# Attention stage of a transformer block in a new order on all engines, each tile's scores in banks of its own, and the row scale taken from the transposed input

## The chip, the cores and the metric

The kernel runs on the 8 cores of one Trainium2 chip. Every core computes 256 of the 2048 tokens (two tiles of 128), with no exchange between cores; the 64 tokens ahead of its own ("halo") it computes again, for keys and values alone. The metric is the device time in microseconds of the slowest core.

## The reference, cut to what matters

```python
h = rms_norm(x, norm_mix_pre)                    # row scale rsqrt(mean(x*x) + eps)
z = h @ w_in                                     # q 512 | k 128 | v 128 | u 512 | v' 512 columns
q, k = apply_rope(q), apply_rope(k)              # t1*c - t2*s, t2*c + t1*s
a_out = window_sink_attention(q, k, v, sinks)    # 8 heads, 2 key heads; chunk of 64 reads itself and the one before
g = gelu(z[..., o3:])
s_out = u * (W_s @ layer_norm(v') + b)           # spatial gating, blocks of 128
mix = concat(rms_norm(a_out), rms_norm(s_out)) @ w_out
x = x + rms_norm(mix, norm_mix_post)
x = x + rms_norm(swiglu(rms_norm(x, norm_ffn_pre)), norm_ffn_post)
```

All data is float32. Before the first token the mask is a large negative number, which the kernel adds as a bias to the scores of the first half of tile 0 (it is zero on all cores but the first).

## The kernel before, in words

Each engine has an instruction list written out by hand, with semaphores between the lists; nothing is reordered by a scheduler. A float32 product is made of three matmuls (lines 796 to 798): ScalarE rounds a weight piece of 128x1024 to `w_hi` (`split_hi`), VectorE forms the rest `w_lo = w_raw - w_hi` (`split_lo`), and the same is done to the activations. 90 pieces of weights stream through a ring of 12 slots in the order in which TensorE uses them: two pieces for k and v (`kv`, loaded in four halves), four for q (`Q0`..), four for the gating input v' (`V0`..), four for u (`U0`..), eight of `w_out` (`WO0`..), then gate and up (`FF0`..) and down. SyncE issues all loads, in one queue.

TensorE's list is the backbone. It warms up with 19 transposes of an identity, then goes through the stages kv (banks Z and KH), q (bank pair S34), v' (V56), u (Z01), out (MIX: S34 for tile 0, Z01 for tile 1), gate and up, down. One k-step of a stage is six matmuls of 512 columns. Between k-steps the attention's small jobs stand: `turn_k` and `turn_q` (transposes of the rotated k and q), `scores`, `turn_probs`, `weighted` (probabilities by values), `turn_mix` (transposes of the normed attention (0) or gating (1) output), `spatial`. Banks: the scores of both tiles go to S34, one after the other, and the transposed probabilities overwrite them there.

What feeds them: the row scale `rstdx` comes from three ScalarE squares of 128x1024 over the token-major input (`stats_x`, two own tiles and the halo, loaded for it), and GpSimd's power. ScalarE scales the values by it (`values`), VectorE forms the two rotation products from it (`rope_products`), GpSimd adds them (`rotate_k` L277, `rotate_q` L283), TensorE transposes. VectorE copies the transposed keys (`keys`), adds the bias and takes the maxima (`maxima`), and after the exponentials of ScalarE (`exps`) copies, normalises and scales (`probs_copy`, `attended`, `mix_A`). The sequences of these calls at the ends of the engines' functions set the order.

## Time and profile before

| | |
|---|---|
| three timed runs, us | 285.51, 286.25 (median), 287.09 |
| the profiled execution, us | 285.36, of which the slowest core's span is 283.2 |
| spans of cores 0 to 7, us | 282.9, 282.4, 282.1, 282.0, 282.2, 282.8, 281.7, 283.2 |
| busy, core 7 | TensorE 95%, its weight loads 79%, VectorE 59%, ScalarE 50%, GpSimd 8% |
| VectorE busy tenths, core 7, 40 slices | 0762798888888856455654664556545299520222 |
| granted TensorE clock, core 7, 40 slices | 9599999999999999999999999999999999999998 |
| share of DMA engines busy, core 7, 40 slices | 6999999952363564845836648457475965600011 |
| chain of waits, core 7 | TensorE 76%, DMA 6%, ScalarE 4%, VectorE 4%, SyncE's queue 4%, GpSimd 3% |

A slice is 7.1 us. The span runs from the first to the last instruction of a core; the profiled execution's time is 2.2 us more than the longest span. A busy TensorE overlaps consecutive matmuls, so the pace of a stage is read from start to start: 48 matmuls of 512 columns take 10.9 us. The chain of waits is followed back from the last instruction.

### The profile page before, as it was taken

Reading aid. Unit: us, or ns where it says so; the run is one execution under the profiler, and the core shown is the slowest. Engines: PE = TensorE matmul, PEld = TensorE weight load, DVE = VectorE, ACT = ScalarE, POOL = GpSimd, SP = SyncE. Lnnn points to the kernel's source line nnn. Section 1 sums busy time; section 2 is a strip of 40 time slices with the busy share of each in tenths; the row PEclk is TensorE's granted clock in tenths of the full one; section 3 lists DMA queues with packets and bytes.
Section 4 is the critical chain, followed back from the end, with each engine's and each line's share of the span. In section 5 each row is a group of like instructions: output and inputs, shape, how many; then the busy total and the mean of one; then the engine's idle time right before and its main releaser. Section 6 shows DMA issues by size and latency. Waiting matters only on the chain.

```text
span 283.2 us, 3529 instructions; the slowest of 8 cores (281.7 to 283.2 us)
## 1 busy us (share of the span) xinstructions
PE 269.3 (95%) x1370; PEld 223.6 (79%) x1370; DVE 166.7 (59%) x223; ACT 142.7 (50%) x235; POOL 22.3 (8%) x44
## 2 busy tenths in 40 slices
PE   5699989999999999999999999999999999999992
PEld 5698858877887888888888888888888888888881
DVE  0762798888888856455654664556545299520222
ACT  2856755894675694355344543554445196410100
POOL 1000360113311120000000000000000000000101
PEclk9599999999999999999999999999999999999998
DMA  6999999952363564845836648457475965600011
GB/s 116 332 317 325 308 327 315 338 172 74 98 201 130 167 182 161 249 113 190 238 133 223 156 175 260 95 208 219 153 223 171 275 193 181 218 1 0 2 74 74
DMA packets 16576, 52.30 MB, mean 185 GB/s; under 512 B 2352, under 2 KB 3504, under 8 KB 16560
## 3 DMA queue, kind: packets, MB, share of 16 engines
q1 hardware_dynamic: 16416, 52.07, 59.5%
q8 instruction: 11, 0.18, 0.2%
q10 hardware_dynamic: 144, 0.01, 0.1%
q14 instruction: 5, 0.04, 0.1%
HBM read 51.02 MB, written 1.05 MB: 184 GB/s over the span
## 4 chain that ended last, share of the span: by engine, by line
PE 76%; DMA 6%; ACT 4%; DVE 4%; SPq 4%; POOL 3%; issue 1%; DVEq 0%; POOLq 0%; ACTq 0%
PE S L798 11%; PE S L796 11%; PE S L797 11%; PE V L796 8%; PE V L798 8%; PE V L797 8%; DMA w_raw<-weights 6%; PE Z L798 5%; PE Z L796 5%; PE Z L797 5%; POOL qrot L283 2%; SPq L216 1%; ACT probs L376 1%; DVE ropeB L562 1%; PE KH L972 1%
## 5 line engine op out<-in xcount | busy, mean ns | idle before, releaser
L549 DVE TENSOR_TENSOR w_lo<-w_raw,w_hi 128x1024 fp32r<-128x1024 f32 x78 | 93.2, 1235 | 23.4 <-ACT w_hi L346 23.4
L346 ACT ACTIVATE w_hi<-w_raw 128x1024 fp32r<-128x1024 f32 x78 | 78.3, 1053 | 10.7 <-DMA w_raw<-weights 10.7
L796 PE MATMUL V<-w_hi,h2T_hi 128*128 128x512 f32 x96 | 38.2, 398 | 0.7 <-DVE h2T_lo L680 0.7
L798 PE MATMUL V<-w_hi,h2T_lo 128*128 128x512 f32 x96 | 37.5, 391 | 0.0
L797 PE MATMUL V<-w_lo,h2T_hi 128*128 128x512 f32 x96 | 37.4, 389 | 0.0
L796 PE MATMUL S<-w_hi,h2T_hi 128*128 128x512 f32 x80 | 31.6, 395 | 0.0
L798 PE MATMUL S<-w_hi,h2T_lo 128*128 128x512 f32 x80 | 31.2, 390 | 0.0
L797 PE MATMUL S<-w_lo,h2T_hi 128*128 128x512 f32 x80 | 31.2, 390 | 0.0
L796 PEld LDWEIGHTS V<-w_hi,h2T_hi 128*128 128x128 f32 x96 | 18.0, 188 | 4.9 <-issue 1.1
L798 PEld LDWEIGHTS V<-w_hi,h2T_lo 128*128 128x128 f32 x96 | 18.0, 188 | 3.9
L437 ACT ACTIVATE sil<-V,rstdy 128x256 f32<-128x256 f32 x12 | 5.7, 476 | 30.4 <-PE V L798 30.4
L797 PEld LDWEIGHTS V<-w_lo,h2T_hi 128*128 128x128 f32 x96 | 18.0, 188 | 3.6
L437 ACT ACTIVATE sil<-S,rstdy 128x256 f32<-128x256 f32 x10 | 4.8, 475 | 30.3 <-PE S L798 30.3
L692 DVE SCALAR_TENSOR_TENSOR act<-V,rstdy,sil 128x256 f32<-128x256 f32 x12 | 5.8, 484 | 21.6 <-ACT sil L437 21.6
L798 PEld LDWEIGHTS S<-w_hi,h2T_lo 128*128 128x128 f32 x80 | 15.0, 188 | 3.2
L797 PEld LDWEIGHTS S<-w_lo,h2T_hi 128*128 128x128 f32 x80 | 15.0, 188 | 3.0
L796 PEld LDWEIGHTS S<-w_hi,h2T_hi 128*128 128x128 f32 x80 | 15.0, 188 | 3.0
L796 PE MATMUL Z<-w_hi,actT_hi 128*128 128x512 f32 x44 | 17.2, 391 | 0.0
L692 DVE SCALAR_TENSOR_TENSOR act<-S,rstdy,sil 128x256 f32<-128x256 f32 x10 | 4.8, 484 | 20.9 <-ACT sil L437 20.9
L798 PE MATMUL Z<-w_hi,actT_lo 128*128 128x512 f32 x44 | 17.1, 389 | 0.0
L797 PE MATMUL Z<-w_lo,actT_hi 128*128 128x512 f32 x44 | 17.1, 389 | 0.0
L798 PE MATMUL S<-w_hi,actT_lo 128*128 128x512 f32 x44 | 17.1, 389 | 0.0
(191 smaller groups left out, 472.5 us busy)
## 6 DMA issues: line engine op xcount, KB each, us to landing
w_raw<-weights SPq DMA_DIRECT2D x86, 512.0 KB, 6.0
xT<-xt SPq DMA_DIRECT2D x8, 160.0 KB, 7.5
w_raw<-weights SPq DMA_DIRECT2D x4, 256.0 KB, 7.5
xtok<-x_tok SPq DMA_DIRECT2D x2, 512.0 KB, 13.3
out<-y SPq DMA_DIRECT2D x4, 256.0 KB, 2.1
xtok_halo<-x_tok SPq DMA_DIRECT2D x1, 512.0 KB, 15.3
postm<-post_mix SPq DMA_DIRECT2D x1, 512.0 KB, 10.5
postf<-post_ffn SPq DMA_DIRECT2D x1, 512.0 KB, 13.0
```

What stands on the lines that cost most here:

```text
L216: e.dma_start(xT[:, k, :], xt[:, k, :]).then_inc(xT_in[k], 16)
L283: e.tensor_tensor(qrot[t][:, :].rearrange("p (i kv d) -> p kv i d", kv=KVH, d=HD), ropeA[:, 0:AW].rearrange(qv, kv=KVH, d=HD), ropeB[:, 0: ...
L346: ins = e.activation(w_hi[s][:, :], w_raw[s][:, :], ACT.Copy)
L376: ins = e.activation(probs[:, chunk(h)], S34[:, h // PAIRS, chunk(h % PAIRS)], ACT.Exp, bias=mneg[t][:, h:h + 1], scale=HD ** -0.5, accum_ ...
L437: e.activation(sil[t][:, :], FF[n % 4][:, 0:GW], ACT.Silu, scale=rstdy[:, t:t + 1]).then_inc(sil_done, 1)
L549: e.tensor_tensor(w_lo[s][:, :], w_raw[s][:, :], w_hi[s][:, :].bitcast(F32), ALU.subtract).then_inc(w_split, 1)
L562: ins = e.scalar_tensor_tensor(out=rb[:, :, a, :], in0=zz[:, :, 1 - a, :], scalar=r, in1=c[:, :, 32 + 32 * a:64 + 32 * a].to_broadcast([P, ...
L692: e.scalar_tensor_tensor(out=act[t][:, :], in0=FF[n % 4][:, GW:2 * GW], scalar=rstdy[:, t:t + 1], in1=sil[t][:, :], op0=ALU.mult, op1=ALU. ...
L796: e.matmul(out_ap, lhi, rhi, start=start, stop=False)
L797: e.matmul(out_ap, lhi, rlo, start=False, stop=False)
L798: return e.matmul(out_ap, llo, rhi, start=False, stop=stop)
L972: ins = e.transpose(TURN[g % 2][:, j * TOK + t * P:j * TOK + (t + 1) * P], act[t][:, chunk(j)], ident[:, :])
```

## The change

- **Row scale.** The halo's token-major load, `stats_x`, and the separate load of the gains go away. ScalarE squares each of the eight 128x320 pieces of the transposed input (`square_x`), VectorE adds them up (`add_x`, seven sums), TensorE sums over the partitions by three one-column matmuls after the fourth k-step of the q stage (`sum_x`), VectorE takes the mean (`mean_x`), GpSimd the power.
- **Loads.** The gains and the first two pieces of the transposed input are one load (`x_first`, 128x664), the other six are three loads of 128x640; each stands ahead of a half of the kv weights. The token-major input comes after four pieces of `w_out`. ScalarE now rounds both first input pieces ahead of the first weights.
- **Rotation.** The sums move from GpSimd to VectorE, directly behind their products.
- **Keys and bias.** The copies of the keys and the bias move from VectorE to ScalarE (`keys`, `mask_ahead`). The sink's negative is made once (`negate_sinks`), which shortens the chain from maximum to exponential by one operation; the sink's exponential comes after the others.
- **Banks.** The scores and transposed probabilities of tile 0 are in Z01, those of tile 1 in S34, and each tile has its own `probs`. Gate and up start in S34 in place of V56; down uses Z01 and V56.
- **Order.** All attention jobs come earlier in TensorE's list, and the out stage is reordered; the remainders of the normed input are signalled one 128-column piece at a time.

TensorE around `turn_k`, before: KH is the bank of the transposed keys, krot the rotated keys, V the v' stage, w_hi_56 its second piece.

```order
L797 MATMUL V<-w_lo_80,hx_hi 128x512
L798 MATMUL V<-w_hi_56,hx_lo 128x512
L830 MATMUL KH<-ident,krot_121 128x128
L830 MATMUL KH<-ident,krot_122 128x128
L830 MATMUL KH<-ident,krot_123 128x128
L796 MATMUL V<-w_hi_56,hx_hi 128x512
L797 MATMUL V<-w_lo_80,hx_hi 128x512
```

The same place of the changed kernel (S with w_hi_54 is the last piece of the q stage, V with w_hi_55 the first of v'):

```order
L864 MATMUL S<-w_lo_78,hx_hi 128x512
L865 MATMUL S<-w_hi_54,hx_lo 128x512
L896 MATMUL KH<-ident,krot_123 128x128
L896 MATMUL KH<-ident,krot_124 128x128
L896 MATMUL KH<-ident,krot_125 128x128
L863 MATMUL V<-w_hi_55,hx_hi 128x512
L864 MATMUL V<-w_lo_79,hx_hi 128x512
```

The transposes of the keys move three k-steps ahead, to the seam of the q and v' stages.

VectorE at the rotation of q, before (ropeA and ropeB are the products, w_lo_81 the remainder of V2, kT and kA the copies of the keys):

```order
L556 SCALAR_TENSOR_TENSOR ropeA<-S,rstdx,cs 128x512
L562 SCALAR_TENSOR_TENSOR ropeB<-S,rstdx,cs 128x8x32 x2
L549 TENSOR_TENSOR w_lo_81<-w_raw_69,w_hi_57 128x1024
L582 COPY kT<-KH 128x384
L583 COPY kA_125<-KH 128x64
L584 COPY kA_125<-KH 128x64
L556 SCALAR_TENSOR_TENSOR ropeA<-S,rstdx,cs 128x512
L562 SCALAR_TENSOR_TENSOR ropeB<-S,rstdx,cs 128x8x32 x2
```

And of the changed kernel (qrot is the rotated q):

```order
L594 SCALAR_TENSOR_TENSOR ropeA<-S,rstdx,cs 128x512
L600 SCALAR_TENSOR_TENSOR ropeB<-S,rstdx,cs 128x8x32 x2
L632 TENSOR_TENSOR qrot_121<-ropeA,ropeB 128x2x4x64
L587 TENSOR_TENSOR w_lo_81<-w_raw_69,w_hi_57 128x1024
L594 SCALAR_TENSOR_TENSOR ropeA<-S,rstdx,cs 128x512
L600 SCALAR_TENSOR_TENSOR ropeB<-S,rstdx,cs 128x8x32 x2
L632 TENSOR_TENSOR qrot_122<-ropeA,ropeB 128x2x4x64
```

The sums have come into the list, and the copies of the keys are gone from it.

VectorE in the out stage, before (sB is the gating output, w_lo_81 and w_lo_82 the last two pieces of `w_out`, mixT_lo from KH the remainder for tile 0's second half):

```order
L646 SCALAR_TENSOR_TENSOR sB_114<-V,sgub,gu_112 128x128 x4
L653 TENSOR_SCALAR sB_113<-sB_113,rsB 128x512
L545 SCALAR_TENSOR_TENSOR w_lo_81<-w_raw_69,gain,w_hi_57 128x1024
L653 TENSOR_SCALAR sB_114<-sB_114,rsB 128x512
L657 TENSOR_TENSOR mixT_lo_103<-KH,mixT_hi_101 128x512
L545 SCALAR_TENSOR_TENSOR w_lo_82<-w_raw_70,gain,w_hi_58 128x1024
L657 TENSOR_TENSOR mixT_lo_104<-T,mixT_hi_102 128x512
```

And of the changed kernel:

```order
L697 SCALAR_TENSOR_TENSOR sB_116<-V,sgub,gu_114 128x128 x4
L583 SCALAR_TENSOR_TENSOR w_lo_78<-w_raw_66,xfirst,w_hi_54 128x1024
L708 TENSOR_TENSOR mixT_lo_106<-T,mixT_hi_104 128x512
L704 TENSOR_SCALAR sB_115<-sB_115,rsB 128x512
L704 TENSOR_SCALAR sB_116<-sB_116,rsB 128x512
L583 SCALAR_TENSOR_TENSOR w_lo_79<-w_raw_67,xfirst,w_hi_55 128x1024
L583 SCALAR_TENSOR_TENSOR w_lo_80<-w_raw_68,xfirst,w_hi_56 128x1024
L583 SCALAR_TENSOR_TENSOR w_lo_81<-w_raw_69,xfirst,w_hi_57 128x1024
L583 SCALAR_TENSOR_TENSOR w_lo_82<-w_raw_70,xfirst,w_hi_58 128x1024
L708 TENSOR_TENSOR mixT_lo_105<-KH,mixT_hi_103 128x512
```

Four remainders of `w_out` now stand between the gating output and `mixT_lo` of tile 0.

The diff, cut to its core:

```diff
@@ loads (SyncE)
             for h in range(4):
+                load_x(h)
                 load_kv(h)
-                load_xT(2 * h)
-                load_xT(2 * h + 1)
             for p in range(Q0, V0):
                 load_piece(p)
-            for t in (0, 1, HALO):
+            e.dma_start(cs[:, :, :], rope).then_inc(cs_in, 16)
...
+            for p in range(WO0, WO0 + 4):
+                load_piece(p)
+            for t in range(TILES):
                 e.dma_start(xtok[t][:, :], x_tok[t, :, :]).then_inc(xtok_in[t], 16)
@@ ScalarE
+            def square_x(k):
+                e.wait_ge(xT_in[k // 2], 16)
...
+                e.activation(sq[k % 4][:, :], xT(k), ACT.Square).then_inc(sq_done, 1)
+            def keys():
+                e.wait_ge(k_full, 1)
+                e.activation(kT[:, :], KH[:, 0:3 * P], ACT.Copy)
+                e.activation(kA1[:, 0:CH], KH[:, P:P + CH], ACT.Copy)
+                e.activation(kA1[:, CH:P], KH[:, CH:P], ACT.Copy).then_inc(k_done, 1)
+            def mask_ahead():
...
+                e.activation(ahead, ahead, ACT.Identity, bias=bias[0:CH, 0:1]).then_inc(masked, 1)
-            for h in range(4):
-                kv_hi(h)
-                x_hi(2 * h)
-                x_hi(2 * h + 1)
...
+            x_hi(0)
+            x_hi(1)
+            kv_hi(0)
+            square_x(0)
...
+            split_hi(V0 + 1)
             values()
...
@@ VectorE
+            def add_x(k):
+                e.wait_ge(sq_done, k + 1)
...
+                e.tensor_tensor(xsum[:, :], (xsum if k > 1 else sq[0])[:, :], sq[k % 4][:, :],
+                                ALU.add).then_inc(xsum_done, 1)
+            def mean_x():
+                e.wait_ge(ssx_full, 1)
+                e.tensor_scalar(msx[:, :], T7[:, 0:3], 1.0 / D, EPS, ALU.mult, ALU.add).then_inc(msx_done, 1)
@@ TensorE
+            def sum_x():
+                e.wait_ge(xsum_done, KD - 1)
+                for t in range(3):
+                    ins = e.matmul(T7[:, t:t + 1], xsum[:, X_OF[t]], ones[:, :], start=True, stop=True)
+                ins.then_inc(ssx_full, 1)
...
                 z_step(q_banks, Q0, HALF, range(TILES), k)
+                if k == 3:
+                    sum_x()
+            turn_k()
...
             for k in range(KD):
                 z_step(v_banks, V0, HALF, range(TILES), k)
+                if k == 1:
+                    turn_q(0)
                 if k == 2:
-                    turn_k()
+                    scores(0)
                 if k == 3:
-                    turn_q(0)
+                    turn_q(1)
                 if k == 4:
-                    scores(0)
-                    turn_q(1)
+                    scores(1)
+                if k == 6:
+                    turn_probs(0)
+            weighted(0)
...
                 z_step(u_banks, U0, HALF, range(TILES), k)
-                if k == 1:
-                    turn_probs(0)
+                if k == 0:
+                    turn_probs(1)
                 if k == 2:
-                    weighted(0)
-                    scores(1)
-                if k == 5:
+                    weighted(1)
                     turn_mix(0, 0)
-                    turn_probs(1)
-                if k == 6:
-                    weighted(1)
-            out_upper(0, range(0, 2))
+            turn_mix(0, 1)
             spatial(0)
             spatial(1)
-            out_upper(0, range(2, 3), lambda: turn_mix(0, 1))
-            out_upper(0, range(3, 4))
-            out_upper(1, range(0, 2))
+            out_upper(0, range(0, 4))
+            out_upper(1, range(0, 1))
             turn_mix(1, 0)
-            out_upper(1, range(2, 4))
             turn_mix(1, 1)
+            out_upper(1, range(1, 3))
             for c in range(KD // 2, KD):
                 out_lower(0, 0, c)
             for c in range(KD // 2, KD):
                 out_lower(0, 1, c)
+            out_upper(1, range(3, 4))
...
-            gate_up(0, 0, range(0, 5))
+            gate_up(0, 0, range(0, 6))
             turn_h2(1, 0)
             turn_h2(1, 1)
-            gate_up(0, 0, range(5, KD))
+            gate_up(0, 0, range(6, KD))
```

## Rows read from the trace of the kernel before

The stretches are those of core 7, the slowest, unless a group says otherwise. Z, S, V, T stand for the banks Z01, S34, V56, T7; L796 to L798 are the three matmuls of a product.

**Rows 1.** TensorE's waits, core 7: engine, line, releaser: total us, times, longest.

```profile
PE Z L796 <- DVE hx_lo L530: 4.1, 1, 4.1
...
PE T L838 <- POOL qrot L283: 1.4, 2, 0.8
...
PE S L864 <- ACT probs L376: 0.4, 1, 0.4
...
PE T L897 <- DVE aO L625: 0.4, 1, 0.4
...
PE V L796 <- DVE h2T_lo L680: 0.7, 1, 0.7
```

**Rows 2.** Timeline of TensorE, core 7: start us, duration, engine, line, operation.

```profile
9.54 0.58 PE L796 MATMUL Z<-w_hi,hx_hi 128*128 128x256 f32 x1 [4.08 <-DVE hx_lo L530]
...
20.74 0.40 PE L796 MATMUL S<-w_hi,hx_hi 128*128 128x512 f32 x1
...
31.65 0.39 PE L796 MATMUL V<-w_hi,hx_hi 128*128 128x512 f32 x1
...
38.16 0.66 PE L838 MATMUL T<-ident,qrot 128*128 128x128 f32 x4 [0.54 <-POOL qrot L283]
...
66.83 1.95 PE L887 MATMUL V<-vn,sgu_w 128*128 128x128 f32 x16
...
91.45 0.47 PE L796 MATMUL V<-w_hi,h2T_hi 128*128 128x512 f32 x1 [0.66 <-DVE h2T_lo L680]
```

**Rows 3.** Windows, core 7: busy times by engine, then granted clock, DMA share, GB/s.

```profile
9.00:10.00 1.00, 0.46 (x2) 0.46 (x3) 0.95 (x2) 0.91 (x3) 0.00 (x0) 0.50 0.94 273
...
16.00:18.00 2.00, 2.00 (x19) 2.00 (x19) 0.43 (x1) 1.06 (x1) 0.00 (x0) 1.00 1.06 307
```

**Rows 4.** Timeline of ScalarE, core 7: its first two pieces of work, and the first of the values.

```profile
7.48 0.63 ACT L336 ACTIVATE w_hi<-w_raw 128x512 fp32r<-128x512 f32 x1 [4.82 <-DMA gain<-gains]
...
8.34 1.01 ACT L331 ACTIVATE hx_hi<-xT,gain 128x320 fp32r<-128x320 f32 x2 [0.23 <-DMA xT<-xt]
...
29.09 0.35 ACT L362 ACTIVATE vB<-Z,rstdx 128x128 f32<-128x128 f32 x1
```

**Rows 5.** DMA issues by line: KB each, median us to landing.

```profile
xT<-xt SPq DMA_DIRECT2D x8, 160.0 KB, 7.5
```

**Rows 6.** TensorE's waits on core 6, whose span is the shortest.

```profile
PE Z L796 <- DVE hx_lo L530: 2.2, 2, 1.3
...
PE V L796 <- DVE w_lo L549: 1.2, 2, 0.8
```

**Rows 7.** Timeline of VectorE, core 7.

```profile
30.73 0.35 DVE L556 SCALAR_TENSOR_TENSOR ropeA<-Z,rstdx,cs 128x128 f32<-128x128 f32 x1 [0.29 <-ACT vA L362]
...
32.66 1.22 DVE L549 TENSOR_TENSOR w_lo<-w_raw,w_hi 128x1024 fp32r<-128x1024 f32 x1
...
34.31 0.75 DVE L556 SCALAR_TENSOR_TENSOR ropeA<-S,rstdx,cs 128x512 f32<-128x512 f32 x1 [0.43 <-POOL krot L277]
...
34.98 0.87 DVE L562 SCALAR_TENSOR_TENSOR ropeB<-S,rstdx,cs 128x256 f32<-128x256 f32 x2
...
56.75 2.48 DVE L545 SCALAR_TENSOR_TENSOR w_lo<-w_raw,gain,w_hi 128x1024 fp32r<-128x1024 f32 x2
...
61.51 0.69 DVE L629 BATCH_NORM_STATS2 st<-gv 128x6 f32<-128x512 f32 x1 [0.28 <-ACT gv L393]
...
63.15 0.68 DVE L657 TENSOR_TENSOR mixT_lo<-KH,mixT_hi 128x512 fp32r<-128x512 f32 x1
...
69.29 0.49 DVE L625 TENSOR_SCALAR aO<-aO,rsA 128x512 f32<-128x512 f32 x1 [0.71 <-POOL rsA L262]
...
71.76 2.15 DVE L646 SCALAR_TENSOR_TENSOR sB<-V,sgub,gu 128x128 f32<-128x128 f32 x8
```

**Rows 8.** Timeline of GpSimd, core 7.

```profile
27.96 0.87 POOL L262 TENSOR_TENSOR rstdx<-msx,mhalf 128x3 f32<-128x3 f32 x1
...
35.92 2.19 POOL L283 TENSOR_TENSOR qrot<-ropeA,ropeB 128x512 f32<-128x512 f32 x1 [1.72 <-DVE ropeB L562]
```

More of the change, by code:

```diff
@@ new lines, in _ @@
+            for p in range(V0, U0):
+                load_piece(p)
+            for dst, src in ((sinkb, sinks), (bias, halo_bias), (sgub, sgu_bt)):
+                e.dma_start(dst[:, :], src).then_inc(consts_in, 16)
+            for p in range(U0, WO0):
+                load_piece(p)
+            for dst, src in ((lng, ln_g), (lnb, ln_b)):
+                e.dma_start(dst[:, :], src).then_inc(norms_in, 16)
+            e.dma_start(sgu_w[:, :, :], sgu_wt).then_inc(norms_in, 16)
+            for p in range(WO0, WO0 + 4):
+                load_piece(p)
@@ L461, in _ @@
-            for t in (0, 1, HALO):
-                stats_x(t)
+            x_hi(0)
+            x_hi(1)
+            kv_hi(0)
+            square_x(0)
+            x_hi(2)
+            x_hi(3)
+            kv_hi(1)
+            square_x(1)
+            x_hi(4)
+            x_hi(5)
+            kv_hi(2)
+            square_x(2)
+            square_x(3)
+            x_hi(6)
+            x_hi(7)
+            kv_hi(3)
+            square_x(4)
+            split_hi(Q0)
+            square_x(5)
+            split_hi(Q0 + 1)
@@ L463, in _ @@
+            square_x(6)
+            square_x(7)
+            split_hi(Q0 + 2)
+            split_hi(Q0 + 3)
             split_hi(V0)
+            split_hi(V0 + 1)
             values()
-            for p in range(V0 + 1, U0):
-                split_hi(p)
+            split_hi(V0 + 2)
+            keys()
             queries(0)
-            for p in range(U0, WO0):
-                split_hi(p)
+            mask_ahead()
+            split_hi(V0 + 3)
             queries(1)
+            split_hi(U0)
@@ L708, in store_ready @@
                                        in1=xtok[t][:, half(a)], op0=ALU.mult, op1=ALU.add).then_inc(y_done, 1)
-            e.wait_ge(gains_in, 16)
-            for h in range(4):
-                kv_lo(h)
-                x_lo(2 * h)
-                x_lo(2 * h + 1)
-            for p in range(Q0, V0):
-                split_lo(p)
+            x_lo(0)
+            kv_lo(0)
+            x_lo(1)
+            x_lo(2)
+            x_lo(3)
+            kv_lo(1)
+            add_x(1)
+            x_lo(4)
+            x_lo(5)
+            kv_lo(2)
+            add_x(2)
+            add_x(3)
+            x_lo(6)
+            x_lo(7)
+            kv_lo(3)
+            split_lo(Q0)
+            add_x(4)
+            split_lo(Q0 + 1)
+            add_x(5)
+            split_lo(Q0 + 2)
+            add_x(6)
+            add_x(7)
+            split_lo(Q0 + 3)
+            mean_x()
             split_lo(V0)
@@ L822, in z_step @@
                         ins.then_inc(z_done, 1)
-                if k % per == per - 1:
+                if last and k % per == per - 1:
                     piece_used(p, ins)
@@ L1098 @@
     shared = {
-        "weights": np.concatenate([pieces(w) for w in streamed]),
-        "gains": np.concatenate([cols(norm_mix_pre), cols(norm_out_attn, norm_out_sgu), cols(norm_ffn_pre)],
-                                axis=1),
+        "weights": np.concatenate([pieces(w) for w in streamed[1:]]),
+        "kv_weights": streamed[0].reshape(4, 2, P, 2 * KVW).transpose(0, 2, 1, 3).reshape(4, P, 4 * KVW),
         "post_mix": bcast(norm_mix_post), "post_ffn": bcast(norm_ffn_post),
```

289 lines of the change are left out of this document (145 added, 144 removed).

## The prediction

> **What bounds the kernel now.** I read the busy table and the granted clock first, then TensorE's waits, then its timeline by stages, then the lists of the other engines where TensorE waits for them. TensorE is busy for 95% of the span; from its first weight product at 9.54 [rows 2] it hardly stops. So only three things can be gained: the start, the time at the lower clock, and the gaps in the attention stage. The waits of core 7 show them [rows 1]: 4.1 us for the first input, 1.4 for the rotated q in two waits, 0.4 for the probabilities, 0.4 for the normed attention output, 0.7 for the remainder of the normed input. The last four are 2.9 us together. The clock: from 9 to 15 us it is 0.50, the 1.2 GHz level, after an idle stretch of 4.1 us, and 1.00 from 16 us on [rows 3]. At 1.00 a kv matmul of 256 columns takes a little over half of the 0.227 us of one with 512 (10.9 us for 48), 0.12, so the 72 of the stage would take 8.6; they took 20.74 - 9.54 = 11.2 [rows 2]: 2.6 us go to the clock. Everything behind 91.45, two thirds of the time, keeps its instructions, only in other banks, and I count it at nothing; its cover is TensorE's own work.
>
> The sums stand against the profiled execution, 285.36 us (span 283.2 and 2.2 around it). It is 0.89 below the median of the runs, 286.25, to which I add the difference.
>
> **The start.** Before, ScalarE began when the gains landed (7.48 after 4.82 us of waiting) and needed the first input at 8.34 [rows 4]; TensorE started 1.2 us later, at 9.54. Now the gains don't gate any more, but the first load holds two input pieces and 332 KB, and the kv half behind it 256 KB: 588 KB against 416 KB before. At the 0.33 MB per us that the loads reach later (rows 3 have 307 GB/s from 16 us on) that is 0.5 us more. Also, two input pieces are rounded ahead of the weights, one of them new there: 0.5 us (two take 1.01 [rows 4]). Against that stand the gains' gate, and that TensorE then finds the second k-step ready. Part of a later start is given back where the clock returns at the same moment. The eight squares add ScalarE work of 8 x 0.5 = 4 us in place of three squares and their reads (3.8 us by the same engine's pace), four of them ahead of the last kv weights: at the low clock, with 1.9 us per k-step, TensorE does not notice; at the full clock (1.1 us per k-step) ScalarE needs 2 x 0.5 + 0.6 + 0.5 = 2.1 us for two k-steps against TensorE's 2.2, just enough. Bounds: on core 6 the longest wait for the first input was 1.3 us against 4.1 [rows 6], so if core 7's loads land like that, 2.8 us can go and the clock's 2.6 with it; if larger loads only land later, +0.9, or much more if the clock stays low (last rival). I take 0, nearest to the landings, which stay at 7.5 us from issue whether a load has 160 KB [rows 5] or 256.
>
> The Trainium skill, TensorE: Matmul & The Clock Gate, "What's actually happening", says that the throttled state is the default and activity releases it. By that rule a stretch of idling ahead of the first product keeps costing its 2.6 us as long as the input comes late, and the trace agrees (0.50 behind the idle stretch).
>
> **The waits that go.** The rotated q: GpSimd's sum takes 2.19 us [rows 8]. On VectorE it is one two-input operation of 128x512, nearest row 0.68 [rows 7], so the chain from products to transpose is 1.5 us shorter, while VectorE has 2 x 0.65 + 3 x 0.25 = 2.1 us more; the keys' copies (512 columns in all) and the bias (512) leave it, at 0.68 each and a little for the splitting in three. Sum on VectorE: about +0.5 us. But TensorE now asks two k-steps (2.7 us) earlier, so I check against q0, the start of the q stage. A k-step is (31.65 - 20.74)/8 = 1.36 us [rows 2]. `sum_x` comes at q0 + 5.5; three one-column matmuls with their weight loads, which no row shows: I take 0.35 (their nearest row is three transposes' 0.49 with its tail), bounds 0.1 and 0.8. Mean at 6.2, power 0.87 [rows 8] to 7.1, the first two value copies 2 x 0.36 [rows 4] to 7.9; the products of k took 1.93 for three (30.73 to 32.66 [rows 7]), with three sums 2.8: keys rotated at 10.7. TensorE transposes them at 11.3: no wait, 0.5 us spare. Then V1's remainder 1.15, q's products 1.55 (34.31 to 35.85 [rows 7]), sum 0.65: q of tile 0 at q0 + 14.2, against `turn_q(0)` at 11.3 + 0.35 + 2.7 = 14.4. For tile 1: 14.2 + 3.35 = 17.5 against 18.7. The chain holds with 0.2 us to spare; the 1.4 us go.
>
> A rule speaks against this: GPSIMD Engine Reference in the Trainium skill, section 3.1, measures a two-input sum on GpSimd at 1.96 times VectorE's. By it the sum would take 2.19/1.96 = 1.1 us, and the first transpose would wait 0.3 us. VectorE's row of this size has 0.68, so I keep 0.65.
>
> Probabilities and output: tile 1's scores don't wait for tile 0's copies any more, as they have their own banks. Exponentials of tile 0 end 0.9 us, those of tile 1 about 1.2 us ahead of their transposes; `turn_mix(0,1)` stands at q0 + 41.2, its input is ready at 38.9. So 0.4 and 0.4 go. The remainder of the normed input: eight operations took 2.16 us, 0.27 each, and TensorE needed four; with one it can start 0.8 us sooner than 91.45, more than the gap of 0.66 [rows 2]: 0.7 goes. The second half of the rows' input keeps its chain (remainders, gains, sum) while TensorE comes 0.4 us earlier relative to it and does one k-step more (0.7) first: about 0.2 us of waiting comes in its place.
>
> **What comes instead.** Behind the second `weighted`, VectorE has no idle time left up to tile 0's `mixT_lo`: 0.61 for the output, 2 x 1.64 statistics (61.51 to 63.15), 0.60, 0.40 (the row of 0.49 with its overlap), 2 x 0.67, three remainders of `w_out` at 1.20 (two in 2.48), the gate 2.15, 1.20, 0.60, 2 x 0.40, four more remainders 4.8, and 0.6: 20.0 us [rows 7], and 0.2 to 1.0 us of waits for the second GELU and for GpSimd's scale. TensorE in the same stretch: 0.44 + 5 x 1.36 + 0.44 + 1.75 (spatial, 66.83 to the next product [rows 2]) + 4 x 1.39 + 1.39 + 0.88 + 2 x 1.39 = 20.0. Then `out_lower` waits for `mixT_lo`, behind four remainders in VectorE's list. I take 0.5 us, bounds 0 and 2 (every operation of this stretch 5% longer gives 1 more).
>
> ScalarE gains the copies of the keys and the bias, some 1.5 us; they lie beside v' products. Its queue has all weight pieces early: the 1.5 MB of token-major input no longer stand ahead of V0. On core 6, which starts sooner, TensorE waited 1.2 us for V0's remainder [rows 6]; that goes there too, but core 6 is not the one that counts. Banks, GpSimd's shorter list and SyncE's fewer issues: nothing, with no wait on them in that stretch.
>
> **Sum.** 0 (start) - 1.4 - 0.4 - 0.4 - 0.7 + 0.35 (`sum_x`) + 0.2 + 0.5 = -1.85; the gaps that TensorE's timeline itself shows are 0.1 smaller than the waits: -1.75. Profiled 283.6, median 284.5 us.
>
> **Rivals.** *VectorE becomes the bound.* The chain from mean to transposes has 0.2 to 0.5 us to spare and the out stage none; with operations a little longer the stalls are 2 us and cancel the gain: 286.25 - 2.9 + 0.35 + 0.2 + 2 = 285.9. For it: VectorE's busy share is 8 tenths in the slices from 42 to 99 us (the table). Against it: it starts on the keys at q0 + 7.9 = 28.6 in place of 30.73 [rows 7], and its list grows by 0.5 only. Chance 0.27.
>
> *The start improves too.* Half of what core 7 lost against core 6 and half the clock's 2.6: -1.4 - 1.3 = -2.7 at best, of which I take 1.7, with the waits' -1.75: 282.8. For it: fewer, longer loads and no gate by the gains. Against: more bytes ahead. Chance 0.20.
>
> *The start becomes worse and the clock stays low.* First load lands late, three ScalarE operations stand ahead of the first weights, and TensorE, starting at about 10.4, runs the whole kv stage at 1.2 GHz: 72 x 256 columns / 1.2 GHz = 15.4 us instead of 11.2, +4.1 rounded down, and +0.9: 286.25 - 1.75 + 5.0 = 289.5. It decides against the change from +3.2 us in the start on. For it, as mechanism, the rule on the clock above. Against: by 16 us the kv stage had left the low clock [rows 3]. Chance 0.08.
>
> **Chances.** My forecast has 0.45, its own range 283.7 to 285.3. Half a per cent is 1.4 us, about what a measurement of this kernel can tell from no change. Faster, below 284.8: three quarters of the forecast (0.34), the better start (0.20) and a bit of the first rival: 0.55. Same: the rest of the forecast and most of the first rival, 0.35. Slower: the last rival and 0.02: 0.10. The range for 8 of 10 goes from the better start to a first rival with 2 us more stall than the gain: 282.4 to 286.8.
>
> **What would show it.** Right: no wait of `turn_q` for qrot, VectorE's sum near 0.65 us, gate and up starting about 70.7 - 1.8 = 68.9 us after the first q product, a wait of `out_lower` for `mixT_lo` of 0.2 to 1 us. Wrong: a first product of core 7 later than 10.5 or earlier than 8.5, a clock back later than 16, waits for krot or `w_lo` in the v' stage, or a `mixT_lo` wait beyond 1.5 us.

## The result, and the profile after

The changed kernel takes 283.32 us (median of its runs) beside 285.51 us for the kernel before on the same chip. The ratio of the two is 0.9897, with a 95% interval of 0.9868 to 0.9927: about 1.0% or 2.9 us faster, which is above the half per cent that can be told from no change. Runs of 300 us and more occurred for both kernels, with the clock of one die low; they are left out of every ratio here, and where a median below holds them, the ratio is the number to read. The profiled executions differ by about the same amount: 285.36 us before, 282.35 us after.

The forecast was 284.5 us, faster. The time lies in the range, on the side of the second rival (the start improves too, 282.8 us). How it came about differs from the working in several steps, and the experiments are about those.

The page of the changed kernel (its slowest core, 6) begins with the busy time of each engine:

```profile
PE 269.0 (96%) x1376; PEld 222.4 (79%) x1376; DVE 168.8 (60%) x231; ACT 143.2 (51%) x241; POOL 15.4 (5%) x39
```

TensorE has gone from 95% to 96% and GpSimd from 8% to 5%; the shares of VectorE and ScalarE are within one point of what they were. What moved is found only core by core and stage by stage.

First, TensorE's waits on core 7 of the changed kernel (engine, tile and line, releaser: total us, times, longest), the answer to [rows 1].

```profile
PE Z L863 <- DVE w_lo L575: 2.6, 3, 1.8
PE T L1054 <- POOL ident L275: 1.5, 1, 1.5
PE S L863 <- DVE mixT_lo L708: 0.8, 1, 0.8
PE KH L896 <- DVE krot L623: 0.4, 1, 0.4
```

The waits for qrot, probs, aO and h2T_lo are gone. Two have come: 0.8 us for `mixT_lo`, which was forecast, and 0.4 us for `krot`, which was not. In place of the one wait of 4.1 us for the first input stand 2.6 us in three waits for remainders of the kv weights.

Next TensorE's timeline on the same core (start, duration, engine, line, operation, idle time ahead of it and what ended it), the answer to [rows 2].

```profile
7.40 0.36 PE L863 MATMUL Z<-w_hi,hx_hi 128*128 128x256 f32 x1 [1.76 <-DVE w_lo L575]
...
17.85 0.50 PE L863 MATMUL S<-w_hi,hx_hi 128*128 128x512 f32 x1
...
23.47 0.72 PE L902 MATMUL T<-ones,xsum 128*128 128x1 f32 x6
24.05 0.48 PE L863 MATMUL S<-w_hi,hx_hi 128*128 128x512 f32 x1
...
30.19 0.55 PE L896 MATMUL KH<-ident,krot 128*128 128x128 f32 x3 [0.42 <-DVE krot L623]
30.49 0.48 PE L863 MATMUL V<-w_hi,hx_hi 128*128 128x512 f32 x1
...
33.49 0.66 PE L910 MATMUL T<-ident,qrot 128*128 128x128 f32 x4
...
74.75 0.50 PE L863 MATMUL S<-w_hi,mixT_hi 128*128 128x512 f32 x1 [0.84 <-DVE mixT_lo L708]
...
88.08 0.47 PE L863 MATMUL S<-w_hi,h2T_hi 128*128 128x512 f32 x1
```

The same three marks as in [rows 2]: q starts at 17.85 us in place of 20.74, gate/up at 88.08 in place of 91.45, and between the two lie 70.2 us in place of 70.7. Core 7 was the slowest before; the slowest core of the changed kernel (6) has q at 18.03 and gate/up at 88.14. Behind gate/up both kernels take the same, some 192 us. So of the 3.4 us that gate/up comes earlier on core 7, 2.9 are the start, which I had put at 0, and only 0.5 lie between q and gate/up, where I had put all of 1.8. Two of the signs of being wrong that the prediction names are there: core 7's first product at 7.40 us, earlier than 8.5, and a wait for krot.

Read alone, this says "the start did it". The experiments show that this reading is too short.

### The profile page after: what moved, and what is told of

It is laid out like the page before. It is cut to its first block, busy times and chain, and to the rows that moved or that the text cites. A ratio compares the mean times of both kernels' runs of the same rounds, so it can differ in the third digit from the quotient of the medians.

```text
span 280.1 us, 3551 instructions; the slowest of 8 cores (279.2 to 280.1 us)
## 1 busy us (share of the span) xinstructions
PE 269.0 (96%) x1376; PEld 222.4 (79%) x1376; DVE 168.8 (60%) x231; ACT 143.2 (51%) x241; POOL 15.4 (5%) x39
## 4 chain that ended last, share of the span: by engine, by line
PE 85%; DVE 4%; DMA 3%; ACT 2%; POOL 2%; issue 1%; SPq 1%; DVEq 0%; POOLq 0%; ACTq 0%
PE V L863 12%; PE V L865 11%; PE V L864 11%; PE S L863 9%; PE S L865 9%; PE S L864 9%; PE Z L863 6%; PE Z L865 6%; PE Z L864 6%; DMA xrest<-x_rest 3%; DVE w_lo L583 2%; PE KH L1037 1%; PE T L1037 1%; ACT w_hi L350 1%; PE T L942 1%
## 5 line engine op out<-in xcount | busy, mean ns | idle before, releaser
L863 PE MATMUL S<-w_hi,h2T_hi 128*128 128x512 f32 x96 | 38.1, 397 | 0.0
L865 PE MATMUL S<-w_hi,h2T_lo 128*128 128x512 f32 x96 | 37.5, 390 | 0.0
L864 PE MATMUL S<-w_lo,h2T_hi 128*128 128x512 f32 x96 | 37.4, 390 | 0.0
L863 PE MATMUL V<-w_hi,h2T_hi 128*128 128x512 f32 x80 | 31.7, 396 | 0.0
L865 PE MATMUL V<-w_hi,h2T_lo 128*128 128x512 f32 x80 | 31.2, 390 | 0.0
L864 PE MATMUL V<-w_lo,h2T_hi 128*128 128x512 f32 x80 | 31.1, 389 | 0.0
L863 PEld LDWEIGHTS S<-w_hi,h2T_hi 128*128 128x128 f32 x96 | 18.0, 188 | 4.0 <-issue 0.3
L864 PEld LDWEIGHTS S<-w_lo,h2T_hi 128*128 128x128 f32 x96 | 18.1, 188 | 3.5
L863 PE MATMUL V<-w_hi,actT_hi 128*128 128x512 f32 x44 | 17.1, 389 | 0.0
L865 PE MATMUL V<-w_hi,actT_lo 128*128 128x512 f32 x44 | 17.1, 389 | 0.0
```

What stands on the lines that cost most here:

```text
L863: e.matmul(out_ap, lhi, rhi, start=start, stop=False)
L864: e.matmul(out_ap, lhi, rlo, start=False, stop=False)
L865: return e.matmul(out_ap, llo, rhi, start=False, stop=stop)
```

## The experiments

Each kernel was timed in five rounds against the kernel before. "The stage sum" is the time from the first q product to the first gate/up product on TensorE.

**Two at the start.** The changed kernel with the old first loads (new lines are +):

```
- load_x(h); load_kv(h)                     # gains + 2 pieces of x in one load, then kv
+ load_kv(h); load_xT(2*h); load_xT(2*h+1)  # gains by a DMA of their own
- x_hi, x_hi, kv_hi    (the same at the x_lo, kv_lo)
+ kv_hi, x_hi, x_hi
```

> The changed kernel with the first loads of the kernel before: gains apart on ScalarE's queue, eight loads of 160 KB for xT, kv first at the loads and at both splits. The attention order, the row scale and all else stay changed. Theory S (the gain is the start on the slowest core, 2.7 us of q's start, plus 0.5 us behind it): the slowest core's q starts near 20.7 us again and its gate/up at 20.7 + 70.2 = 90.9 us, the time is 2.5 us over the changed kernel's, 285.8 us, ratio to before 0.998. Rival A (the gain is the reordered attention stage and the start of one execution is chance): 283.3 us, ratio 0.990, the start differing from core to core but not in the median time.

Measured: 283.96 us, ratio 0.9945 (0.9926 to 0.9965). q started at 16.98 to 20.20 us over the cores (17.15 to 18.08 in the changed kernel), gate/up at up to 90.30, stage sum 70.0 to 70.2 as before the edit (69.4 on core 2, which had no wait for krot). Between the two theories: the old loads make some cores late, and they cost about half of the gain, not all of it.

The mirror of it, the kernel before with the new first loads and nothing else:

> The kernel before with the first loads of the changed one alone: gains inside the first load of 332 KB, three loads of 320 KB for the rest of xT, x ahead of kv at the loads and both splits; the token-major x still comes ahead of V0, the row scale and the attention stage are as before. Theory S with its cap (cores that began q at 17.1 to 17.7 us reached gate/up at 90.0 to 90.3 us, not at 88, since V0 lies behind 1.5 MB of token-major x): q at 17.7 to 18.1 us on all cores, gate/up near 90.2 us, so 1.2 us off the slowest core's 91.45: 284.3 us, ratio 0.996. Without the cap it would be 2.7 us: 282.8 us, ratio 0.990. Rival A: 285.5 us, ratio 1.000.

Measured: 285.18 us, ratio 0.9989 (0.9972 to 1.0005). Nothing that can be told from no change, although q started at 17.26 to 18.35 us on all cores: theory S misses, also with its cap. What ate it is in TensorE's waits on core 1 of this kernel:

```profile
PE V L806 <- DVE w_lo L557: 2.0, 2, 1.6
```

and in ScalarE's timeline ahead of it:

```profile
22.69 1.06 ACT L364 ACTIVATE squares<-xtok 128x1024 bf16<-128x1024 f32 x1 [1.75 <-DMA xtok<-x_tok]
...
27.58 1.06 ACT L357 ACTIVATE w_hi<-w_raw 128x1024 fp32r<-128x1024 f32 x1 [1.14 <-DMA w_raw<-weights]
```

The second row is V0's rounding: ScalarE is free at 26.4 us and waits for V0 to land. Three loads of 512 KB of token-major x stand ahead of it on the queue. Its remainder is then ready at 29.9 us, however early q began, and TensorE, ready for v' at 28.3, waits 1.6 us. On this core gate/up starts at 90.89 us, on core 2 even at 91.52.

**Which part of the start.** The changed kernel with the gains alone taken out of the first load (`e.dma_start(gainb, gains)` on ScalarE's queue):

> The changed kernel with the 12 KB of gains as a DMA of their own on ScalarE's queue again, the loads of x and kv as in the changed kernel. If it is the gains that held ScalarE (4.82 us of waiting at w_hi in the kernel before), its first hx_hi falls from 3.7 us back to 6 to 7.5 us on some cores, q starts up to 2.7 us later there and the time is 1 to 2.5 us over the changed kernel's: 284.3 to 285.8 us. If it is the size and the order of the x loads, it is the changed kernel's time, 283.3 us, within 0.5 us.

Measured: 282.90 us, ratio 0.9911 (0.9891 to 0.9932): the changed kernel's. On core 7 ScalarE's first work then began at 5.29 us against 4.68; that the gains landed 0.6 us later makes no difference that the times can tell. In the kernel before ScalarE waited 4.82 us "for the gains", but the first input was there only at 8.34 us, with 0.23 us of waiting for it [rows 4]: without the gains' gate the start would have hung on that load.

The kernel before with 36 in place of 19 transposes as warm-up (`for _ in range(36)`), so that the clock stays up:

> The kernel before with 36 transposes of ident in place of 19 ahead of the first product, so that TensorE is busy until about 9.0 us and the clock doesn't fall in the kv stage. If the granted clock of 0.50 is what made q late on the slowest cores (kv stage 11.2 us there, 8.6 at full clock), q starts at 17.7 to 18.2 us on all cores; with the cap by V0's remainder gate/up starts near 90.2 us and the time is 1.2 us less, 284.3 us, ratio 0.996. If the stage goes by its input, which lands until some 14 us, the full clock gives back under 0.5 us: 285.1 to 285.5 us, ratio 0.999.

Measured: 285.65 us, ratio 1.0004 (0.9985 to 1.0023). The clock did what was wanted; the windows of core 5, the latest of this kernel, show it (start and end, length, busy us of PE, PEld, DVE, ACT, POOL with instructions, granted clock, DMA share, GB/s):

```profile
8.00:10.00 2.00, 0.87 (x8) 0.63 (x7) 1.57 (x3) 1.64 (x4) 0.00 (x0) 1.00 1.03 272
10.00:12.00 2.00, 2.00 (x19) 2.00 (x19) 1.81 (x5) 1.75 (x4) 0.00 (x0) 1.00 1.01 331
```

Its kv stage took 8.80 us, as the 8.6 that I had worked out for the full clock, and q started at 18.53 there. But v' still waited 1.1 us in two waits, for the remainders of V0 and V1, and gate/up started at 91.33. What I had put down to the clock is nearly all there at q (8.80 us for the stage against 11.2) and worth nothing at the end of this kernel, where the capped theory had 1.2 us. In the changed kernel core 0 has the low clock, behind 1.95 us of idle time, and isn't the latest for it:

```profile
8.00:10.00 2.00, 2.00 (x12) 2.00 (x11) 1.80 (x4) 1.03 (x3) 0.00 (x0) 0.50 0.97 302
```

It ran at 0.50 there and began q at 17.65, ahead of core 6 (18.03), which waited for its loads at 1.00.

**The load queue.** The changed kernel with two 512 KB loads put back ahead of V0:

```
+ for t in range(TILES): e.dma_start(xtok[t], x_tok[t]).then_inc(xtok_in[t], 16)
  e.dma_start(cs, rope)
  for p in range(V0, U0): load_piece(p)
  ...
- for t in range(TILES): e.dma_start(xtok[t], x_tok[t]).then_inc(xtok_in[t], 16)
```

> The changed kernel with the two 512 KB loads of token-major x (needed in it only from 82 us on) put back ahead of the v' pieces on the load queue, nothing else moved. Theory L (before, V0 landed at 27 us because 1.5 MB of token-major x stood ahead of it, and its remainder stopped TensorE at the v' stage however early q had started): V0 and V0+1 land 1 MB at 0.31 MB a us = 3.3 us later, at 25 and 26.8 us; ScalarE converts V0+1 ahead of the values, so the rotated k is late by 1.5 to 2 us more and gate/up starts near 90 us: time 1.5 to 2 us over the changed kernel's, 285.0 us, ratio 0.996. Rival (the loads were hidden, the gain is in the order of the engines' work): the changed kernel's time, 283.0 to 283.3 us, ratio 0.990.

Measured: 285.59 us, ratio 1.0007 (0.9987 to 1.0027), where theory L had 0.996. The whole gain is gone with these two lines. The slowest core was 4: ScalarE's timeline, then TensorE's wait on it.

```profile
25.41 1.06 ACT L352 ACTIVATE w_hi<-w_raw 128x1024 fp32r<-128x1024 f32 x1 [4.60 <-DMA w_raw<-weights]
27.38 1.06 ACT L352 ACTIVATE w_hi<-w_raw 128x1024 fp32r<-128x1024 f32 x1 [0.91 <-DMA w_raw<-weights]
28.35 0.35 ACT L369 ACTIVATE vB<-Z,rstdx 128x128 f32<-128x128 f32 x1
```

```profile
PE KH L896 <- DVE krot L623: 2.9, 1, 2.9
```

V0 and V0+1 land at 25.4 and 27.4 us (22.2 and 23.6 on core 7 of the changed kernel), the values stand behind V0+1 in ScalarE's order, the rotated k behind the values. The new order asks for k three k-steps sooner than the old one, which is my reason for this edit costing more than theory L said; no run tests it apart.

**The reordered engines alone.** The last kernel keeps the changed one's first loads, load queue and row scale, and has the attention stage of the kernel before:

```
- turn_k() ahead of v'; turn_q(0), scores(0), turn_q(1), scores(1) behind k = 1, 2, 3, 4
+ turn_k(), turn_q(0) behind k = 2, 3; scores(0), turn_q(1) behind k = 4; scores(1) in u
- krot, qrot summed on VectorE; SC = [Z01, S34]; probs[2]
+ rotate_k, rotate_q on GpSimd; S34 for both tiles; one probs
```

> The changed kernel's first loads, load queue order and row scale from transposed x (squares, sums, sum_x and the power alone on GpSimd), with the kernel before's attention stage: turn_k two k-steps into v', one bank for both score tiles, rotation sums on GpSimd, its order on every engine and its banks in the out stage and in gate/up. Theory: most of the gain is that q starts early and V0 is there in time, and the reordered engines are worth little by themselves: the stage from the first q product to gate/up was 69.9 us in the kernel before on a core that waited for no v' piece, add 0.6 to 0.7 us of sum_x: 70.6 us against the changed kernel's 70.15; time 0.5 us over the changed kernel's, ratio to before 0.991 to 0.992. Rival (the reordered engines carry the gain): with V0 in time the GpSimd sums still cost their two waits (1.6 us), probs, attended and h2T another 1.5 us, and the stage is 71.5 us or more: 1.4 us over the changed kernel's or more, ratio 0.995 or higher.

Measured: 283.50 us, ratio 0.9936 (0.9911 to 0.9961), stage sum 70.7 to 70.9 us, near the theory's 70.6. The ratio lies between what the two theories expected; the stage sum, which the start doesn't disturb, is the theory's. TensorE's waits on core 7, behind the two of the start:

```profile
PE T L903 <- POOL qrot L303: 0.8, 1, 0.8
PE V L861 <- DVE h2T_lo L728: 0.7, 1, 0.7
PE S L935 <- ACT probs L398: 0.4, 1, 0.4
PE T L968 <- DVE aO L671: 0.3, 1, 0.3
```

No wait for a v' piece any more, and one of qrot's two is gone without the sum being moved. So start, queue and row scale together carry about 0.6% of the 1.0%, the reordered engines the rest (0.6 us in the stage sums; the two intervals overlap, so its size is not settled by the times alone).

**Rotation sums.** The changed kernel with q's two sums back on GpSimd:

```
- e.tensor_tensor(qrot[t], ropeA, ropeB, ALU.add).then_inc(rot_done, 1)   # in rope_q, VectorE
+ the same instruction in GpSimd's list behind the power
```

> The changed kernel with the two sums of the rotated q back on GpSimd (2.19 us each in the kernel before, 0.69 us on VectorE in the changed one); k's sums stay on VectorE. In the new order turn_q(0) stands two k-steps into v' (33.5 us) and found qrot(0) done at 33.46: with GpSimd's sum qrot(0) is done near 35, TensorE waits 1.5 us there; turn_q(1) stands two steps (2.6 us) behind, and qrot(1) comes 3 to 4 us after qrot(0): another 0.5 to 1 us. Time 1.5 to 2.5 us over the changed kernel's, 285 us, ratio 0.996. If TensorE's wait is given back later (VectorE has 1.4 us less to do), under 1 us.

Measured: ratio 0.9961 (0.9941 to 0.998), as expected, 1.8 us over the changed kernel by the ratios. TensorE waits 1.5 us once, at `turn_q(0)`; the second wait that was expected, at `turn_q(1)`, did not come. GpSimd's timeline of this kernel, core 7, and VectorE's beside it:

```profile
32.69 2.11 POOL L318 TENSOR_TENSOR qrot<-ropeA,ropeB 128x512 f32<-128x512 f32 x1 [6.61 <-DVE ropeB L607]
36.58 1.27 POOL L318 TENSOR_TENSOR qrot<-ropeA,ropeB 128x512 f32<-128x512 f32 x1 [1.78 <-DVE ropeB L607]
```

```profile
32.47 1.21 DVE L594 TENSOR_TENSOR w_lo<-w_raw,w_hi 128x1024 fp32r<-128x1024 f32 x1
```

The second sum is the same instruction and takes 1.27 us: VectorE had nothing with two SBUF inputs to do then. The first one had a split beside it and took 2.11.

**GpSimd's power.** The chain at the krot wait has the same pattern. GpSimd and VectorE on core 7 of the changed kernel:

```profile
24.54 1.70 POOL L313 TENSOR_TENSOR rstdx<-msx,mhalf 128x3 f32<-128x3 f32 x1 [23.08 <-DVE msx L614]
```

```profile
24.31 1.21 DVE L587 TENSOR_TENSOR w_lo<-w_raw,w_hi 128x1024 fp32r<-128x1024 f32 x1
```

The power took 0.87 us before [rows 8] and takes 1.70 here. Two kernels take the split away from beside it. The first puts it behind the three `rope_k`:

```
  mean_x()
- split_lo(V0)
  for t in range(3): rope_k(t)
+ split_lo(V0)
```

> The changed kernel with split_lo(V0) behind the three rope_k on VectorE in place of ahead of them, so that nothing runs on VectorE beside GpSimd's power of rstdx. If VectorE's two-input split is what stretched the power from 0.87 to 1.70 us, it takes 0.9 us again, values and k rotation come 0.8 us earlier, TensorE's 0.4 us wait at turn_k is gone: 0.4 us less than the changed kernel, ratio to before 0.9885 to 0.990. If the power is slow for another reason (its inputs, the first power of the engine), it stays 1.7 us, the wait stays at 0.4 us and the time is the changed kernel's.

```profile
25.89 0.87 POOL L313 TENSOR_TENSOR rstdx<-msx,mhalf 128x3 f32<-128x3 f32 x1 [24.43 <-DVE msx L614]
```

The power is 0.87 us (core 2) and the wait at `turn_k` is gone. But the ratio is 0.9925 (0.99 to 0.9949), not the 0.9885 to 0.990 expected: VectorE stood idle for 1.9 us and then had two splits ahead of q's rotation, and TensorE waited 0.4 us for V0's remainder and 0.3 us for qrot. The stage sum rose to 70.4. The second kernel leaves the split where it is and makes it start behind the power:

```
  mean_x()
+ e.wait_ge(rstdx_ready, 1)
  split_lo(V0)
```

> The changed kernel with one wait added on VectorE: split_lo(V0) starts when rstdx is ready, so after GpSimd's power in place of beside it, and still ahead of rope_k. From the runs so far the power takes 0.87 us when VectorE stands and 1.70 us beside the split. Theory P: power 0.87 us, values 0.8 us earlier, the split (1.22 us) lies beside the first values, k's sums are done 0.6 to 0.8 us earlier, the 0.4 us wait at turn_k goes and none comes in its place (the split placed behind rope_k gave back 0.4 us at w_lo and 0.3 us at turn_q): stage from the first q product to gate/up 69.75 us in place of 70.15, time 0.4 us less than the changed kernel, ratio to before about 0.989. Rival: the 0.4 us comes back at turn_q or w_lo, stage 70.15 us or more.

```profile
23.83 0.87 POOL L313 TENSOR_TENSOR rstdx<-msx,mhalf 128x3 f32<-128x3 f32 x1 [22.36 <-DVE msx L614]
```

```profile
24.73 1.23 DVE L587 TENSOR_TENSOR w_lo<-w_raw,w_hi 128x1024 fp32r<-128x1024 f32 x1 [1.06 <-POOL rstdx L313]
```

Measured (rows of core 2): stage sum 69.6 us, no wait at `turn_k`, at `turn_q` or for a piece; ratio 0.9907 (0.9883 to 0.9932). The stage gained 0.5 us; the ratio can't tell it from the changed kernel's 0.9897, since the start differs more than that from one execution to the next (the latest q was at 18.39 here).

**The cost of sum_x.** In the changed kernel the three products lie 0.58 us from the next k-step, which then begins with a 0.1 us longer step: 23.47 to 24.05 above, 0.67 in all. One pass in place of fp32's (each product has two records there, x6 for three):

```
- e.matmul(T7[:, t:t+1], xsum, ones)             # fp32
+ e.matmul(T7[:, 2*t:2*t+2], xsr, ones)          # fp32r, last add writes xsr
```

> The changed kernel with the three products of sum_x in fp32r (the last add writes an fp32r tile, the ones are two fp32r columns), one pass each in place of fp32's several; the row scale is then a little less exact. If TensorE's cost for sum_x (0.67 us between the k-steps around it, forecast at 0.35) is the passes over xsum as weights, it falls to 0.2 to 0.3 us, stage q is 0.4 us shorter (12.1 us in place of 12.5), and time 0.4 us less. If the cost is switching and draining around three small products, it stays within 0.1 us.

```profile
22.49 0.39 PE L904 MATMUL T<-ones,xsr 128*128 128x2 f32 x3
22.74 0.48 PE L865 MATMUL S<-w_hi,hx_hi 128*128 128x512 f32 x1
```

0.25 us in place of 0.58 (core 2): 0.33 us, about half of the cost, hung on the fp32 form. The edit changes the type, the number of passes and that of columns together, so which of them it was is not shown. The q stage is 12.04 to 12.29 us on seven cores, against 12.5; ratio 0.9901 (0.9877 to 0.9924), not to be told from the changed kernel's by the time.

**The out stage.** The changed kernel with the unit that needs no late input ahead of the wait:

```
- out_upper(1, range(1, 3))
+ out_upper(1, range(1, 4))
  for c in ...: out_lower(0, 0, c)
  for c in ...: out_lower(0, 1, c)
- out_upper(1, range(3, 4))
```

> The changed kernel with out_upper(1, 3) ahead of out_lower(0, 0) in place of behind out_lower(0, 1): 1.3 us of TensorE's work that needs no mixT_lo of the lower half stands ahead of the wait of 0.83 us. If the wait is only the order (VectorE is ahead again afterwards), it goes and nothing takes its place: x1 was done 2.2 us ahead of turn_h2(0), which leaves some 0.1 us; 0.8 us less than the changed kernel, ratio to before 0.987 to 0.988. If VectorE bounds the out stage, the time returns as a wait at turn_h2(0) or at h2T_lo and the gain is under 0.3 us.

Measured: 281.64 us, ratio 0.987 (0.9846 to 0.9895). The wait for `mixT_lo` has left the list, none has come, and the out stage is 23.9 us on every core in place of 25.0: 1.1 us for a wait that the list gave at 0.8; the interrupted stream also paid 0.3 in its last and first product.

**Both repairs.** split_between and upper_first together:

> The changed kernel with split_between and upper_first together, the version that the runs point to. The two waits are in different stages and none of the work moves between them, so the savings add: stage from the first q product to gate/up 69.75 less 1.15 (upper_first's out stage took 23.91 us against 25.04) = 68.6 us; time 1.5 us under the changed kernel's, ratio to before 0.985 to 0.9865, 281.2 us. If the start's spread between cores (q at 17.2 to 19.4 us in the runs so far) hides the second gain, ratio 0.987.

Measured: 280.65 us, ratio 0.9851 (0.9828 to 0.9875), the best kernel of the study, stage sum 68.4 to 68.6 us on seven cores (core 2 had 69.3, with 0.7 us of waiting for krot, whose values stood behind the rounding of a piece that landed late). This is all that the list of TensorE's waits on core 7 holds now, with the start's 2.7 us the largest:

```profile
PE Z L864 <- DVE w_lo L575: 2.7, 2, 2.0
PE T L1055 <- POOL ident L275: 1.5, 1, 1.5
```

## Why the prediction was right, and where not

**The start (taken as 0): wrong by 2.7 us on the slowest core.** I argued that 588 KB must come ahead of the first product in place of 416, and that loads land 7.5 us from issue whatever their size. The DMA rows of the slowest core after, the answer to [rows 5], say otherwise for the one that matters:

```profile
xrest<-x_rest SPq DMA_DIRECT2D x3, 320.0 KB, 8.3
...
xfirst<-x_first SPq DMA_DIRECT2D x1, 332.0 KB, 2.9
```

The median of eight loads (7.5 us) stood for the later ones; the very first lands in 2.9 us here, in 2.9 to 4.1 us over the cores. That it finds the queue empty is my reading, not shown by a run. ScalarE's first piece of work is at 4.68 us on core 7 where it was at 7.48 [rows 4]. My better rival had the direction, for half the right reason: it isn't the gains' gate (gains_apart).

**The clock (2.6 us): the number nearly right, its worth wrong.** warm_36 gave back 2.4 us of the kv stage (8.8 in place of 11.2) and nothing at the end. The granted clock was 0.50 behind 4.1 us of idle time on core 7 of the kernel before and behind 1.95 us on core 0 of the changed one, and stayed at 1.00 behind 1.13 us on core 5 of warm_36. The rule of the Trainium skill (TensorE: Matmul & The Clock Gate, "What's actually happening"), that the throttled state is the default and activity releases it, agrees with these rows.

**"Core 6 is not the one that counts" (V0's remainder): the step that was missing.** I saw the 1.2 us that core 6 waited [rows 6] (two waits, 0.8 for V0's remainder and 0.4 for V1's) and that the token-major loads no longer stand ahead of V0, and dropped both as off the slowest core. But the slowest core hung on V0 as well. These are ScalarE's rounding of V0 on core 7 of the kernel before and VectorE's remainder behind it:

```profile
28.12 1.06 ACT L346 ACTIVATE w_hi<-w_raw 128x1024 fp32r<-128x1024 f32 x1 [0.58 <-DMA w_raw<-weights]
```

```profile
29.21 1.23 DVE L549 TENSOR_TENSOR w_lo<-w_raw,w_hi 128x1024 fp32r<-128x1024 f32 x1 [5.83 <-ACT w_hi L346]
```

V0's remainder is ready at 30.44 us, and v' started at 31.65 [rows 2]. From these two I took, for the expectations of new_start and warm_36, that a start earlier by 1.2 us would still pay. It doesn't. Behind the rounding stand, one after the other, the values (29.09 [rows 4]), k's products (30.73), V1's remainder (32.66), q's products (34.31 [rows 7]) and GpSimd's sum (35.92 [rows 8]), up to `turn_q(0)` at 38.16, where TensorE waits for qrot [rows 2]. That wait is the end of the chain from V0, so TensorE had nothing to spare there at all. The three kernels with the old queue and order show it (times in us):

| kernel, core | q | V0's rounding | `turn_q(0)` | gate/up | rounding to gate/up |
|---|---|---|---|---|---|
| before, 7 | 20.74 | 28.12 | 38.16 | 91.45 | 63.33 |
| before, 6 | 17.13 | 26.66 | 36.67 | 89.96 | 63.30 |
| new_start, 1 | 17.26 | 27.58 | 37.60 | 90.89 | 63.31 |
| new_start, 2 | 17.86 | 28.21 | 38.22 | 91.52 | 63.31 |
| warm_36, 5 | 18.53 | 28.07 | 38.09 | 91.33 | 63.26 |

On 22 of the 24 cores of these kernels the last column is 63.26 to 63.34 (63.55 and 63.57 on the other two), while q starts anywhere from 16.62 to 20.74. In the changed kernel V0 lands at 22.2 us (core 7), and it is q that gate/up follows, by 70.1 to 70.2 us on every core. That is why the new start alone gives 0.1%, the queue alone undone takes back everything, and the start alone undone half: the savings are not a sum, the later of two chains counts. My rival's 2.7 us would have come to nothing in a kernel that left the queue as it was. One thing is not separated: the row scale before was ready at 28.83 us [rows 8], 0.3 us ahead of the values that need it, so V0 could not have come much sooner to use without the new row scale. No run has the one without the other.

**The waits that go (-2.9): right in each, for qrot with luck.** qrot, probs, aO and h2T_lo are gone. VectorE's sum takes 0.69 us, 0.65 was forecast. `turn_q(0)` at q0 + 15.6 came later than the forecast's 14.4, as the transposes of k had by then cost their own time and wait. qrot was ready at q0 + 15.6 too, against the forecast's 14.2: both sides of the comparison were late by more than the 0.2 us that it had to spare, and no wait shows because they were late together. One of qrot's two waits also went without the sum being moved (old_order). For the rule that spoke against it (the Trainium skill, GPSIMD Engine Reference, section 3.1, GpSimd's two-input sum at 1.96 times VectorE's), the traces have 1.27 us (q_on_pool, its undisturbed sum) against 0.69 (the changed kernel), 1.84 times. The rule comes near; my division was wrong, since the 2.19 us of [rows 8] held some 0.9 us that were not the sum's.

**`sum_x` (+0.35): 0.67.** In the bounds of 0.1 to 0.8, from transposes as the nearest row. Three transposes leave three records, the three fp32 products left six; with one record each and two columns in fp32r, in sum_one_pass, 0.33 us of it were gone.

**Mean to rotated k (0.5 us to spare): failed, 0.4 us of wait, 0.5 in TensorE's spacing.** The mean came at q0 + 6.4 (24.23), near the forecast's 6.2. The power was taken at 0.87 and took 1.70, about half of the lateness that follows. It ended at q0 + 8.4 in place of 7.1, and k was done at q0 + 12.3 against 10.7, while TensorE had its place for it at 11.9 (forecast 11.3). The working had left `split_lo(V0)` out of this chain, as an operation of another engine.

**`mixT_lo` (+0.5, bounds 0 to 2): 0.8 in the list, 1.1 in the stage.** Place and cause as forecast, VectorE's four remainders of `w_out` ahead of it. upper_first shows that VectorE is not the bound of that stage: with one unit in another place the wait vanishes for good, which speaks against the first rival. Of the last rival (a later start and the low clock for the whole kv stage) only the clock came, on core 0 for some 3 us, and that core was not among the latest.

**`turn_h2(1)` (+0.2): no wait shows.** Small.

**The sum.** From q on: -2.9 + 0.67 + 0.5 + 1.1 = -0.6, and the stage sums say -0.5 (70.7 to 70.2). Forecast was -1.8. With the start's -2.7 in place of 0 the profiled difference would be -3.3; it is -3.0. The forecast of 284.5 us lies only 1.2 us too high because an error of -2.7 and one of +1.2 partly cancelled, and not because the working held. (The forecast was added to 286.25 us, the median of three runs; from the 285.51 of the result the same -1.75 gives 283.8.) And the -2.7 is where q stands, not what the new first loads are worth: before, gate/up followed V0, after, it follows q.

What stays open: how early q begins differs between cores and executions by up to 2 us (the latest core of the kernels with the new first loads had q at 18.08 to 19.35), and no run here tells what decides which core's loads come late.

## What to carry to other kernels

Before costing an earlier start, list what else the next stage needs, and when each lands: the gain is cut at the second latest input, and a core that starts early and yet ends with the others shows that there is one. Follow it to the last wait that it feeds, not only to the first. Where the time from one event to the end of a stage is the same on every core, whatever the others do, that event is the bound. A load that is needed late, ahead of one that is needed now on the same queue, can cost as much as a whole reordering of the engines. When a wait is short and its place is known, put a unit of work that doesn't depend on it in front of it before moving anything between engines.

## What the hardware showed that I had not expected

A GpSimd instruction with inputs in SBUF doesn't run beside VectorE's split with two SBUF inputs. The power of 3 columns took 0.87 us alone and 1.70 beside a split that began 0.23 us ahead of it: 24.31 to the split's end near 25.45, and 0.87 from there is 26.3, where the power ends (26.24). The q sum took 1.27 us alone and 2.11 to 2.19 beside one, a k sum (128x128, core 7 of the kernel before) 0.46 alone and 1.38 beside one. The Trainium skill, SBUF — State Buffer, "SBUF: two separate sides", calls the pair of ports that the two engines share an exclusive lock, held for the whole instruction by the one that started first, also between a VectorE operation with two SBUF inputs and a GpSimd operation that reads SBUF; by that rule a wait for the split's end is what one should see, and the trace agrees. A three-column instruction on the critical chain is then priced by what the other engine has just begun.

The first load of 332 KB landed 2.9 to 4.1 us from its issue over the eight cores of the changed kernel; the 320 KB loads behind it in the same queue took 7.3 to 8.3 us (medians of three).

A break in TensorE's stream of products cost more than the wait shown. At the `mixT_lo` wait of core 7 the last product ahead started at 73.53 us and the next at 74.75: 1.22 us, of which 0.84 are idle, 0.23 the usual pace, and 0.15 come on top. The first behind it took 0.34 to the next start, 0.11 over the pace. So 0.84 us of idle time came to 1.1 of stage, which is also what upper_first gave back.
